# A search and gate stage of a PEER layer: compares that read their counting numbers from a PSUM bank, parts turned one round later, tables stored by groups

## The chip, the cores and the metric

The kernel runs on one core of a Trainium2 chip. The metric is the device time of one execution in microseconds; the time before is the median of three runs.

## The reference, cut to what matters

The kernel computes a deep block (a recurrent and an attention layer with memory attention and MLPs, then an RWKV layer with convolution) that ends in a PEER layer: 512 tokens, each of which picks 16 of 16,384 experts for each of 8 heads. Only this last layer is touched.

```python
q = (h2 @ peer_wq).reshape(bsz, seq, PEER_HEADS, PEER_QDIM)          # 8 heads x 256
s1 = jnp.einsum('bshd,hnd->bshn', q[..., :half], peer_k1)            # 128 keys
s2 = jnp.einsum('bshd,hnd->bshn', q[..., half:], peer_k2)
v1, i1 = lax.top_k(s1, PEER_TOPK)                                    # 16 best
v2, i2 = lax.top_k(s2, PEER_TOPK)
cand = (v1[..., :, None] + v2[..., None, :]).reshape(bsz, seq, PEER_HEADS, 256)
sc, ci = lax.top_k(cand, PEER_TOPK)
experts = (jnp.take_along_axis(i1, ci // PEER_TOPK, axis=-1) * PEER_NKEYS
           + jnp.take_along_axis(i2, ci % PEER_TOPK, axis=-1))
gates = jax.nn.softmax(sc, axis=-1)
# for every token t and its 128 experts k:
z = jnp.einsum('td,tkd->tk', hb, peer_u[experts])
act = jax.nn.gelu(z, approximate=False) * gates
y2 = jnp.einsum('tk,tkd->td', act, peer_v[experts])
```

## The kernel before

The first 128 tokens are done by gathered rows of `peer_u` and `peer_v` (GpSimd issues the gathers, VectorE does the dot products and sums); for the other 384 tokens all 16,384 experts are computed densely, and a gate table that is zero but for the chosen experts multiplies the hidden values. The dense first product (128 "early tiles" of 24 matmuls each) fills TensorE while VectorE searches the top 16 of four rounds of 128 tokens. After each of the rounds 1 to 3 TensorE transposes the round's parts (two key numbers and the gate value), so that the next stage has tokens as columns. In the gate stage 48 steps of 8 tokens build two one-hot tiles by comparing the numbers 0 to 127 with a key number; TensorE multiplies them into gate blocks, which ScalarE copies to a stage and SyncE writes to a DRAM table, with some more early tiles in between. Six early tiles (the tail) stand between the last gate block and the second product; then 32 expert groups follow, each loading its early and its gate table (768 KB each), multiplying them on VectorE, and multiplying the result with `peer_v` on TensorE, while VectorE also sums the gathered `peer_v` rows. Every engine runs its own program in order, so a wait that is written ahead of other work holds that work too.

Of the kernel before, what the change touches and what calls it, by code (L numbers as in the profile page):

```python
# [14 lines left out]
P = 128  # L15
T = 512
D = 1024
CT = D // P
TT = T // P
# [44 lines left out]
ROUND_TILES = (18, 27, 27, 27)  # L64
TAIL_TILES = 6
ROUND_DOTS = 32
# [10 lines left out]
for _name, _n in COLUMNS:  # L77
# [3 lines left out]
SCRATCH = {  # L81
    "gate_table": (WIDE // STAGE_TOKENS, NKEYS, NKEYS * STAGE_TOKENS),
    "early_table": (EXPERT_TILES, P, WIDE),
    "memory_k": (2, CT, P, M),
# [167 lines left out]
def build(nc, dram, out, gate_table, early_table, memory_k, memory_v):  # L252
    ctx = ExitStack()
    with ctx:
# [2394 lines left out]
        u_rows = [place(f"rows_y{j}", 12288 + 2048 + j * D, D) for j in range(2)] + near  # L2649
        v_rows = [place(f"rows_arena{j}", A + 12288 + j * D, D) for j in range(5)] + near  # L2650
        V_FIRST = len(v_rows)
# [4 lines left out]
        rings += [hots, early]  # L2656
        HOTS = range(P // HOT, T // HOT)
        LAST_GATE = 2 * HOTS[-1] + 1
        MIDDLE_TILES = EXPERT_TILES - sum(ROUND_TILES) - TAIL_TILES
# [35 lines left out]
        def sp_early():  # L2695
            for k in range(EXPERT_TILES):
                g, c = k // GROUP, k % GROUP
                sp_loads(load_at["chunk", early_unit(k) // 2] + 3)
                sp.wait_ge(at("gelu", g, c))
                sp.do.dma_start(early_table[k], early.tile(g, c)).then_inc(*sp.land(f"early_written{k % 5}", g, c))  # L2700
                yield
# [9 lines left out]
        def u_due(t):  # L2711
# [7 lines left out]
            return U_RING + 1 + (TT - 1) * ROUND_DOTS + MIDDLE_DOTS * (t - searched) // MIDDLE_TILES  # L2719

        def acc_bank(tk, half):
            return 2 + 3 * half + tk - 1

        def pe_peer():
# [4 lines left out]
            for j in range(2):  # L2729
                bank, empty = banks.take_at(j, "own_rows", j)  # L2730
                pe.wait_ge(empty)
                for i in range(4):
                    o, c = bank[:, i * P:(i + 1) * P], 4 * j + i
                    pe.do.matmul(o, h_hi[:, c, 0:P].bitcast(F32), identity, start=True, stop=False)
                    last = pe.do.matmul(o, h_lo[:, c, 0:P].bitcast(F32), identity, start=False, stop=True)
                last.then_inc(*pe.sig("own_rows", j))
            ahead = early_product()

            def scores(tk):
# [11 lines left out]
            for tk in range(TT):  # L2751
                fill(ahead, 4)
                if tk < TT - 1:
                    scores(tk + 1)
                fill(ahead, ROUND_TILES[tk] - 4)
                if tk:
                    bank, empty = banks.take("peer_turned", tk)
                    pe.wait_ge(empty, at("gate_soft", tk))
                    for j in range(3):
                        last = pe.do.transpose(bank[:, j * P:(j + 1) * P], parts3[:, j * HK:(j + 1) * HK], identity)  # L2760
                    last.then_inc(*pe.sig("peer_turned", tk))
                    banks.give(("peer_turned", tk), ("peer_turned_copy", tk))
            for m in HOTS:
# [11 lines left out]
                fill(ahead, shared_out(MIDDLE_TILES, m))  # L2775
            run(ahead)
            pe_experts()
            pe_block_end("block1")
# [52 lines left out]
        def act_peer():  # L2831
# [11 lines left out]
            scores(0)  # L2843
            g3 = parts3[:, 2 * HK:3 * HK]
            for tk in range(TT):
                fill(ahead, 4)
                if tk < TT - 1:
                    scores(tk + 1)
                fill(ahead, ROUND_TILES[tk] - 4)
                act.wait_ge(at("best_centered", tk))  # L2850
                act.do.activation(g3, g3, ACT.Exp).then_inc(*act.sig("best_exp", tk))
                if tk:
                    act.wait_ge(at("peer_turned", tk))
                    act.do.copy(turned3[:, :, tk * P:(tk + 1) * P], banks.tile("peer_turned", tk)[:, 0:3 * P]
                                .rearrange("p (k t) -> p k t", k=3)).then_inc(*act.sig("peer_turned_copy", tk))
            for m in range(HOTS[0], HOTS[-1] + 2):
                if m <= HOTS[-1]:
                    act.wait_ge(at("hot", m), at("peer_turned_copy", TT - 1))
                    for t in range(4, HOT):
                        key1 = hots.tile(m)[:, 1, t, :]  # L2860
                        act.do.activation(key1, key1, ACT.Identity, scale=turned3[:, 2, HOT * m + t:HOT * m + t + 1]
                                          ).then_inc(*act.sig("hot_scaled_act", m))
# [34 lines left out]
        def act_expert_loads(n):  # L2897

            act.wait_ge([early_written(n, c) for c in range(GROUP)],
                        at("hidden_low", PM, n - 2, GROUP - 1) if n > 1 else at("gate", LAST_GATE))  # L2900
            act.do.dma_start(lates[n % 2], early_table[n * GROUP:(n + 1) * GROUP].rearrange("c p t -> p c t")
                             ).then_inc(*act.land(f"lates_landed{n % 2}", n))
            act.wait_ge(table_written(N_BLOCKS - 2), table_written(N_BLOCKS - 1))
            act.do.dma_start(gates[n % 2].rearrange("p b a t -> p b (a t)"), gate_table.rearrange("b p n -> p b n")
                             [:, :, n * GROUP * STAGE_TOKENS:(n + 1) * GROUP * STAGE_TOKENS]
                             ).then_inc(*act.land(f"gates_landed{n % 2}", n))
# [34 lines left out]
        def dve_peer():  # L2941
# [3 lines left out]
            for tk in range(TT):  # L2945
                dve_search(tk, dots if tk else iter(()))
            numbers = counter.unsqueeze(1).to_broadcast([P, HOT, P])
            for m in HOTS:
                hot, empty = hots.take(m)
                dve.wait_ge(empty, at("peer_turned_copy", TT - 1))  # L2950
                side = [turned3[:, k, HOT * m:HOT * (m + 1)].unsqueeze(2).to_broadcast([P, HOT, P]) for k in range(3)]
# [11 lines left out]
            for n in range(EXPERT_GROUPS):  # L2963
                hi, lo = wide_hidden[n % 2]
                for c in range(GROUP + 1):
# [5 lines left out]
                    if c:  # L2971
                        dve.wait_ge(at("hidden_high", PM, n, c - 1))
                        dve.do.tensor_tensor(lo[:, c - 1, :], lates[n % 2][:, c - 1, :], hi[:, c - 1, :].bitcast(F32),
                                             ALU.subtract).then_inc(*dve.sig("hidden_low", PM, n, c - 1))
                fill(rows, HK // EXPERT_GROUPS)
            for c in range(CT):
# [3 lines left out]
        def dve_search(tk, dots):  # L2980
            work = works[tk % 2]
            sc = work.rearrange("p (g n) -> p g n", g=NQ)
            for g in range(NQ):
                dve.wait_ge(at("peer_scored", tk, g // 4), at("peer_turned_copy", tk - 1) if tk > 1 else None)
                dve_top16(sc[:, g, :], top_v[:, g, :], idx[:, g * TOPK:(g + 1) * TOPK], ("dve_step",))
                fill(dots)
# [41 lines left out]
            pk = work.rearrange("p (n i) -> p n i", i=TOPK)  # L3028
            ti = top_i.rearrange("p (h s) k -> p h s k", s=2)
            for side in range(2):  # L3030
                dve.wait_ge(dve.last)
                dve.do.tensor_tensor(pk, half_f[:, side * HK:(side + 1) * HK].unsqueeze(2).to_broadcast([P, HK, TOPK]),
                                     counter[:, 0:TOPK].unsqueeze(1).to_broadcast([P, HK, TOPK]), ALU.is_equal
                                     ).then_inc(*dve.sig("dve_step"))
                dve.wait_ge(dve.last)
                for hd in range(PEER_HEADS):
                    pv = pk[:, hd * TOPK:(hd + 1) * TOPK, :]
                    dve.do.tensor_tensor(pv, pv, ti[:, hd, side, :].unsqueeze(1).to_broadcast([P, TOPK, TOPK]), ALU.mult  # L3038
                                         ).then_inc(*dve.sig("dve_step"))
                    if hd % 2:  # L3040
                        fill(dots)
                dve.wait_ge(dve.last)
                dve.do.tensor_reduce(parts3[:, side * HK:(side + 1) * HK], pk, AX.X, ALU.add
# [5 lines left out]
            if tk == 0:  # L3049
                dve_own_experts()  # L3050
            dve.wait_ge(at("best_exp", tk))
            dve.do.tensor_reduce(soft_total, g3, AX.X, ALU.add).then_inc(*dve.sig("dve_step"))
# [38 lines left out]
        def pool_peer():  # L3091
# [9 lines left out]
            rows = pool_v_rows()  # L3101
            fill(rows, V_FIRST)
            for n in range(EXPERT_GROUPS):
                for i in range(4):
                    pool_split(min(2 * W["P", "down", n][0] + i + AHEAD, 2 * len(chunks) - 1))
                    fill(rows)
            run(rows)

        def sp_peer():
            ahead = sp_early()  # L3110
            fill(ahead, sum(ROUND_TILES))
            for m in HOTS:
                n = 2 * m + 1
                block, t4 = staged_at(n)
                if t4 + 4 == STAGE_TOKENS:
                    sp.wait_ge(at("gate_staged", n))
                    sp.do.dma_start(gate_table[block], stages[block % 2].rearrange("p a t -> p (a t)")
                                    ).then_inc(*sp.land(f"gate_table_written{block % 2}", block))
# [122 lines left out]
```

## Time and profile before

| What | us |
|---|---|
| median of 3 runs | 3677.94 (3677.23 to 3688.01) |
| the profiled execution, its time | 3687.16 |
| its span in the trace | 3685.9 |
| TensorE busy in the span | 3273.2 (89%) |
| VectorE busy | 2310.7 (63%) |
| GpSimd busy | 1726.7 (47%) |
| ScalarE busy | 1438.1 (39%) |

In the profiled execution the four search rounds lie roughly between 2370 and 2835 us, the gate stage between 2840 and 3050 us, the tail up to about 3095 us, and the expert groups between about 3110 and 3605 us. Shares over the whole span say little on this change, which acts from 2370 us on; stretches are read instead. In the rows, PE is TensorE, DVE is VectorE, ACT is ScalarE, POOL is GpSimd, PEld a weight load of TensorE, and L2953 is line 2953 of the kernel before.

### The profile page before, as it was taken

How to read it: one execution, taken by the hardware profiler on the slowest of the kernel's cores; microseconds unless marked ns; L12 is line 12 of the kernel's file. 1: busy time of each engine (PE TensorE's matmuls, PEld its weight loads, DVE VectorE, ACT ScalarE, POOL GpSimd, SP SyncE). 2: the span in 40 equal slices, each digit the busy share in tenths (PEclk: the TensorE clock that was granted, in tenths of full speed). 3: DMA queues.
4: the chain of work that ended last, by engine and by line, in shares of the span. 5: the costliest groups of instructions: out<-in, count | busy, mean ns of one | idle time of the engine just before them, and what ended most of it. 6: DMA issues, size and time to landing. Idle time of an engine off the chain costs nothing.

```text
span 3685.9 us, 47845 instructions
## 1 busy us (share of the span) xinstructions
PE 3273.2 (89%) x18419; PEld 2768.8 (75%) x18419; DVE 2310.7 (63%) x3744; ACT 1438.1 (39%) x2272; POOL 1726.7 (47%) x930
## 2 busy tenths in 40 slices
PE   6987888999999888999797858998998888999996
PEld 6876667888776676888576735898988887887784
DVE  4275647555544647522586684379899994787675
ACT  4544433223433434233453144233334663333333
POOL 6742323444321323444333022467876555887782
PEclk9998999999999999999898679999999999999998
DMA  5520213444221213423120002268876777999992
GB/s 195 173 70 19 87 58 114 139 147 142 92 63 46 92 58 115 137 92 103 66 70 7 2 30 73 91 231 288 293 284 237 271 266 277 348 346 340 340 339 99
DMA packets 313426, 575.31 MB, mean 156 GB/s; under 512 B 13296, under 2 KB 240624, under 8 KB 295280
## 3 DMA queue, kind: packets, MB, share of 16 engines
q1 hardware_dynamic: 204208, 369.13, 28.8%
q0 software_dynamic: 42432, 152.78, 11.5%
q10 hardware_dynamic: 66560, 50.34, 4.5%
q8 instruction: 148, 2.42, 0.3%
q14 instruction: 78, 0.64, 0.1%
HBM read 515.57 MB, written 56.62 MB: 155 GB/s over the span
## 4 chain that ended last, share of the span: by engine, by line
PE 55%; DVE 20%; POOL 10%; issue 9%; ACT 3%; DMA 2%; POOLq 0%; DVEq 0%; SPq 0%; ACTq 0%
PE bank L463 12%; PE bank L464 12%; PE bank L465 12%; POOL split_low L449 7%; PE twin L463 3%; PE twin L464 3%; PE twin L465 3%; DVE arena L2953 2%; PE bank L544 2%; DVE arena_rw L2260 2%; DVE arena L2952 1%; DVE rows_near L2925 1%; POOL rows_arena L3086 1%; DVE arena L2955 1%; DVE arena L3038 1%
## 5 line engine op out<-in xcount | busy, mean ns | idle before, releaser
L449 POOL TENSOR_TENSOR split_low<-weights,split_high 128x1024 fp32r<-128x1024 f32 x554 | 1366.0, 2471 | 1631.7 <-ACT split_high L441 1628.0
L463 PE MATMUL bank<-normed_high,split_high 128*128 128x384 f32 (+1 forms) x1992 | 736.2, 370 | 40.5 <-issue 23.3
L464 PE MATMUL bank<-normed_low,split_high 128*128 128x384 f32 (+1 forms) x1992 | 726.3, 365 | 0.0
L465 PE MATMUL bank<-normed_high,split_low 128*128 128x384 f32 (+1 forms) x1992 | 725.7, 364 | 0.0
L441 ACT CAST split_high<-weights 128x1024 fp32r<-128x1024 f32 x554 | 568.6, 1045 | 302.1 <-PE bank L465 153.0
L463 PEld LDWEIGHTS bank<-normed_high,split_high 128*128 128x128 f32 x1992 | 379.8, 191 | 86.9 <-issue 45.3
L464 PEld LDWEIGHTS bank<-normed_low,split_high 128*128 128x128 f32 x1992 | 379.6, 191 | 39.4 <-issue 1.7
L465 PEld LDWEIGHTS bank<-normed_high,split_low 128*128 128x128 f32 x1992 | 378.6, 190 | 39.8
L463 PE MATMUL bank<-split_high,wide_hidden_high 128*128 128x512 f32 x768 | 302.0, 393 | 32.1 <-POOL split_low L449 29.3
L464 PE MATMUL bank<-split_low,wide_hidden_high 128*128 128x512 f32 x768 | 300.1, 391 | 0.0
L465 PE MATMUL bank<-split_high,wide_hidden_low 128*128 128x512 f32 x768 | 299.9, 391 | 0.0
L463 PEld LDWEIGHTS bank<-split_high,wide_hidden_high 128*128 128x128 f32 x768 | 145.0, 189 | 69.2 <-ACT split_high L441 33.2
L2879 ACT CAST wide_hidden_high<-lates 128x384 fp32r<-128x384 f32 x128 | 65.3, 514 | 316.2 <-DVE lates L2969 265.1
L2690 ACT ACTIVATE branch<-bank 128x384 f32<-128x384 f32 x128 | 62.9, 492 | 306.9 <-PE bank L465 304.1
L463 PE MATMUL twin<-normed_high,split_high 128*128 128x512 f32 x360 | 148.8, 413 | 29.4 <-issue 15.5
L465 PEld LDWEIGHTS bank<-split_high,wide_hidden_low 128*128 128x128 f32 x768 | 144.9, 189 | 30.3
L464 PEld LDWEIGHTS bank<-split_low,wide_hidden_high 128*128 128x128 f32 x768 | 145.1, 189 | 29.5
L2969 DVE TENSOR_TENSOR lates<-lates,gates 128x384 f32<-128x384 f32 x128 | 116.5, 930 | 80.9 <-DMA gates<-gate_table 80.6
L1529 DVE SCALAR_TENSOR_TENSOR tmp<-weights,scalars,tmp 128x256 f32<-128x256 f32 x168 | 161.7, 962 | 5.1
L463 PE MATMUL bank<-hidden_high,split_high 128*128 128x512 f32 x384 | 150.3, 391 | 0.0
L465 PE MATMUL bank<-hidden_high,split_low 128*128 128x512 f32 x384 | 149.5, 389 | 0.0
L464 PE MATMUL bank<-hidden_low,split_high 128*128 128x512 f32 x384 | 149.4, 389 | 0.0
(625 smaller groups left out, 6543.4 us busy)
## 6 DMA issues: line engine op xcount, KB each, us to landing
weights<-in_w_ff SPq DMA_DIRECT2D x64, 1024.0 KB
weights<-in_peer_u SPq DMA_DIRECT2D x64, 1024.0 KB
weights<-in_peer_v SPq DMA_DIRECT2D x64, 1024.0 KB
weights<-in_cond_w SPq DMA_DIRECT2D x24, 1024.0 KB
early_table<-branch SPq DMA_DIRECT2D x128, 192.0 KB
gate_table<-arena SPq DMA_DIRECT2D x12, 2048.0 KB, 7.7
lates<-early_table ACTq DMA_DIRECT2D x32, 768.0 KB, 9.1
gates<-gate_table ACTq DMA_DIRECT2D x32, 768.0 KB
```

The source lines that it names most:

```text
L441: act.do.copy(unit_tiles(u)[0], raw_unit(u)).then_inc(*act.sig("split_high", u))
L449: pool.do.tensor_tensor(lo, raw_unit(u), hi.bitcast(F32), ALU.subtract).then_inc(*pool.sig("split_low", u))
L463: pe.do.matmul(o, ah, bh, start=first, stop=False)
L464: pe.do.matmul(o, ah, bl, start=False, stop=False)
L465: return pe.do.matmul(o, al, bh, start=False, stop=last)
L544: pe.do.matmul(banks.tile("sum", norm)[:, 0:n], matrix, rhs, start=i == 0, stop=i == count - 1).then_inc(*pe.sig("summed", norm, i))
L1529: dve.do.scalar_tensor_tensor(out=total, in0=wt[:, a, :], scalar=g_act[:, CT + a:CT + a + 1], in1=total, op0=ALU.mult, op1=ALU.add).then_i ...
L2260: dve.do.scalar_tensor_tensor(out=conv[:, c, :], in0=src, scalar=wc, in1=conv[:, c, :], op0=ALU.mult, op1=ALU.add).then_inc(*dve.sig("conv ...
L2690: act.do.activation(s, banks.tile("product", ("early", g), c)[:, 0:WIDE], ACT.Gelu).then_inc(*act.sig("gelu", g, c))
L2879: act.do.copy(wide_hidden[n % 2][0][:, c, :], lates[n % 2][:, c, :]).then_inc(*act.sig("hidden_high", PM, n, c))
L2953: dve.do.tensor_tensor(hot[:, 0], numbers, side[1], ALU.is_equal).then_inc(*dve.sig("dve_step"))
L2969: dve.do.tensor_tensor(s, s, gates[n % 2][:, :, c, :], ALU.mult).then_inc(*dve.sig("gated_hidden", n, c))
```

## The change

The counting numbers 0 to 127 are copied by one matmul with the identity into PSUM bank 7, which is held until the expert groups; the compares of the search and of the gate stage read them there instead of from SBUF. The eight multiplies by head in the search become one over all heads. The exponential of a round's gates is moved on ScalarE to the start of the next round, its sum and division on VectorE to the sixth of 16 searches of the next round, and the transposes and their copy to the tenth early tile of the next round; only the last round's are done at once, after it. The tail is three tiles instead of six, so that three more lie in the gate stage. The gate table and the early table are laid out by expert group, so that the load of a group reads contiguous words of each partition, and the write of a gate block is cut into 512-byte pieces in place of the load. Of the gathered `peer_v` rows three instead of eight are issued ahead of the expert groups, and VectorE sums none in the first group, with one more in four later ones.

```diff
-TAIL_TILES = 6
+TURN_AT = 10
+TAIL_TILES = 3
 SCRATCH = {
-    "gate_table": (WIDE // STAGE_TOKENS, NKEYS, NKEYS * STAGE_TOKENS),
-    "early_table": (EXPERT_TILES, P, WIDE),
+    "gate_table": (EXPERT_GROUPS, P, WIDE // STAGE_TOKENS, GROUP * STAGE_TOKENS),
+    "early_table": (EXPERT_GROUPS, P, GROUP * WIDE),
...
-        v_rows = [place(f"rows_arena{j}", A + 12288 + j * D, D) for j in range(5)] + near
+        v_rows = near + [place(f"rows_arena{j}", A + 12288 + j * D, D) for j in range(5)]
+        COUNTER_BANK, SOFT_AT = 7, 6
...
-                sp.do.dma_start(early_table[k], early.tile(g, c)).then_inc(*sp.land(f"early_written{k % 5}", g, c))
+                sp.do.dma_start(early_table[g][:, c * WIDE:(c + 1) * WIDE], early.tile(g, c)).then_inc(*sp.land(f"early_written{k % 5}", g, c))
+        def rows_at(n):
+            if n == 0:
+                return 0
+            return HK // EXPERT_GROUPS + (n % 8 == 4)
...
+            bank, empty = banks.take_at(COUNTER_BANK, "counter")
+            pe.wait_ge(empty)
+            pe.do.matmul(bank[:, 0:P], identity, counter, start=True, stop=True).then_inc(*pe.sig("counter_kept"))
+            banks.give(("counter",), ("hot_scaled", HOTS[-1]))
+            banks.held[COUNTER_BANK] = True
...
+            def turn(tk):
+                bank, empty = banks.take("peer_turned", tk)
+                pe.wait_ge(empty, at("gate_soft", tk))
+                for j in range(3):
+                    last = pe.do.transpose(bank[:, j * P:(j + 1) * P], parts3[:, j * HK:(j + 1) * HK], identity)
+                last.then_inc(*pe.sig("peer_turned", tk))
+                banks.give(("peer_turned", tk), ("peer_turned_copy", tk))
...
-                fill(ahead, ROUND_TILES[tk] - 4)
-                if tk:
-                    bank, empty = banks.take("peer_turned", tk)
-                    pe.wait_ge(empty, at("gate_soft", tk))
-                    for j in range(3):
-                        last = pe.do.transpose(bank[:, j * P:(j + 1) * P], parts3[:, j * HK:(j + 1) * HK], identity)
-                    last.then_inc(*pe.sig("peer_turned", tk))
-                    banks.give(("peer_turned", tk), ("peer_turned_copy", tk))
+                fill(ahead, TURN_AT - 4)
+                if tk > 1:
+                    turn(tk - 1)
+                fill(ahead, ROUND_TILES[tk] - TURN_AT)
+            turn(TT - 1)
...
             for tk in range(TT):
+                if tk:
+                    soft(tk - 1)
                 fill(ahead, 4)
                 if tk < TT - 1:
                     scores(tk + 1)
-                fill(ahead, ROUND_TILES[tk] - 4)
-                act.wait_ge(at("best_centered", tk))
-                act.do.activation(g3, g3, ACT.Exp).then_inc(*act.sig("best_exp", tk))
-                if tk:
-                    act.wait_ge(at("peer_turned", tk))
-                    act.do.copy(turned3[:, :, tk * P:(tk + 1) * P], ...)
+                fill(ahead, TURN_AT - 4)
+                if tk > 1:
+                    turned(tk - 1)
+                fill(ahead, ROUND_TILES[tk] - TURN_AT)
+            soft(TT - 1)
+            turned(TT - 1)
...
-            act.do.dma_start(lates[n % 2], early_table[n * GROUP:(n + 1) * GROUP].rearrange("c p t -> p c t")
+            act.do.dma_start(lates[n % 2].rearrange("p c t -> p (c t)"), early_table[n]
...
-            act.do.dma_start(gates[n % 2].rearrange("p b a t -> p b (a t)"), gate_table.rearrange("b p n -> p b n")
-                             [:, :, n * GROUP * STAGE_TOKENS:(n + 1) * GROUP * STAGE_TOKENS]
+            act.do.dma_start(gates[n % 2].rearrange("p b a t -> p b (a t)"), gate_table[n]
...
-            numbers = counter.unsqueeze(1).to_broadcast([P, HOT, P])
+            dve_soft(TT - 1)
+            numbers = banks.tile("counter")[:, 0:P].unsqueeze(1).to_broadcast([P, HOT, P])
+            dve.wait_ge(at("counter_kept"))
             for m in HOTS:
                 hot, empty = hots.take(m)
-                dve.wait_ge(empty, at("peer_turned_copy", TT - 1))
+                dve.wait_ge(empty, at("peer_turned_copy", m * HOT // P))
...
-                fill(rows, HK // EXPERT_GROUPS)
+                fill(rows, rows_at(n))
...
-                dve.wait_ge(at("peer_scored", tk, g // 4), at("peer_turned_copy", tk - 1) if tk > 1 else None)
+                dve.wait_ge(at("peer_scored", tk, g // 4))
+                if tk and g == SOFT_AT:
+                    dve_soft(tk - 1)
...
             for side in range(2):
-                dve.wait_ge(dve.last)
-                dve.do.tensor_tensor(pk, half_f[...].to_broadcast([P, HK, TOPK]),
-                                     counter[:, 0:TOPK].unsqueeze(1).to_broadcast([P, HK, TOPK]), ALU.is_equal
-                dve.wait_ge(dve.last)
-                for hd in range(PEER_HEADS):
-                    pv = pk[:, hd * TOPK:(hd + 1) * TOPK, :]
-                    dve.do.tensor_tensor(pv, pv, ti[:, hd, side, :].unsqueeze(1).to_broadcast([P, TOPK, TOPK]), ALU.mult
-                    if hd % 2:
-                        fill(dots)
+                dve.wait_ge(dve.last, at("counter_kept"))
+                dve.do.tensor_tensor(pk, half_f[...].to_broadcast([P, HK, TOPK]),
+                                     numbers.unsqueeze(1).to_broadcast([P, HK, TOPK]), ALU.is_equal
+                fill(dots, 2)
+                dve.wait_ge(dve.last)
+                dve.do.tensor_tensor(pk4, pk4, ti[:, :, side, :].unsqueeze(2).to_broadcast([P, PEER_HEADS, TOPK, TOPK]),
+                                     ALU.mult).then_inc(*dve.sig("dve_step"))
+                fill(dots, 2)
...
             rows = pool_v_rows()
-            fill(rows, V_FIRST)
+            fill(rows, len(near))
...
-                    fill(rows)
+                    fill(rows, 2 if 4 * n + i < V_RING - len(near) - 3 else 1)
...
-                    sp.do.dma_start(gate_table[block], stages[block % 2].rearrange("p a t -> p (a t)")
+                    sp.do.dma_start(gate_table[:, :, block, :].rearrange("g p n -> p g n"),
+                                    stages[block % 2].rearrange("p (g a) t -> p g (a t)", a=GROUP)
```

## Rows read from the trace of the kernel before

**Rows 1.** Waits of TensorE from 2350 to 3690 us: total, times, longest.

```profile
PE bank L2760 <- DVE arena L3057: 33.8, 3, 15.8
PE bank L2771 <- DVE arena L2955: 29.8, 18, 3.7
PE bank L463 <- POOL split_low L449: 29.3, 10, 13.2
```

**Rows 2.** Groups of instructions from 2350 to 3000 us, shapes apart: busy, mean.

```profile
L2953 DVE TENSOR_TENSOR arena<-const_counter,arena 128x1024 f32<-128x1024 f32 x38 | 70.0, 1841 | 0.0
L3038 DVE TENSOR_TENSOR arena<-arena 128x256 f32<-128x256 f32 x64 | 55.7, 917 | 0.3
L2952 DVE TENSOR_TENSOR arena<-const_counter,arena 128x1024 f32<-128x1024 f32 x38 | 46.1, 1213 | 1.6 <-ACT arena L2854 1.6
```

**Rows 3.** Busy time of each engine in a stretch of round 3 and one of the gate stage.

```profile
2700.00:2800.00 100.00, 94.69 (x538) 94.72 (x539) 85.13 (x276) 33.87 (x48) 79.08 (x49) 0.96 0.82 294
...
2850.00:2900.00 50.00, 42.34 (x300) 41.53 (x299) 50.00 (x48) 30.36 (x75) 26.88 (x12) 1.00 0.78 293
```

More of the change, by code:

```diff
@@ L2776, in pe_peer @@
             run(ahead)
+            banks.held[COUNTER_BANK] = False
             pe_experts()
@@ L2844, in act_peer, with soft, turned @@
             g3 = parts3[:, 2 * HK:3 * HK]
+            def soft(tk):
+                act.wait_ge(at("best_centered", tk))
+                act.do.activation(g3, g3, ACT.Exp).then_inc(*act.sig("best_exp", tk))
+            def turned(tk):
+                act.wait_ge(at("peer_turned", tk))
+                act.do.copy(turned3[:, :, tk * P:(tk + 1) * P], banks.tile("peer_turned", tk)[:, 0:3 * P]
+                            .rearrange("p (k t) -> p k t", k=3)).then_inc(*act.sig("peer_turned_copy", tk))
             for tk in range(TT):
+                if tk:
+                    soft(tk - 1)
                 fill(ahead, 4)
@@ L2848, in act_peer @@
                     scores(tk + 1)
-                fill(ahead, ROUND_TILES[tk] - 4)
-                act.wait_ge(at("best_centered", tk))
-                act.do.activation(g3, g3, ACT.Exp).then_inc(*act.sig("best_exp", tk))
-                if tk:
-                    act.wait_ge(at("peer_turned", tk))
-                    act.do.copy(turned3[:, :, tk * P:(tk + 1) * P], banks.tile("peer_turned", tk)[:, 0:3 * P]
-                                .rearrange("p (k t) -> p k t", k=3)).then_inc(*act.sig("peer_turned_copy", tk))
+                fill(ahead, TURN_AT - 4)
[4 more added lines that the diff above has]
+            turned(TT - 1)
             for m in range(HOTS[0], HOTS[-1] + 2):
                 if m <= HOTS[-1]:
-                    act.wait_ge(at("hot", m), at("peer_turned_copy", TT - 1))
+                    act.wait_ge(at("hot", m))
                     for t in range(4, HOT):
@@ L3029, in dve_search @@
             ti = top_i.rearrange("p (h s) k -> p h s k", s=2)
+            pk4, numbers = pk.rearrange("p (h k) i -> p h k i", h=PEER_HEADS), banks.tile("counter")[:, 0:TOPK]
             for side in range(2):
-                dve.wait_ge(dve.last)
-                dve.do.tensor_tensor(pk, half_f[:, side * HK:(side + 1) * HK].unsqueeze(2).to_broadcast([P, HK, TOPK]),
-                                     counter[:, 0:TOPK].unsqueeze(1).to_broadcast([P, HK, TOPK]), ALU.is_equal
-                                     ).then_inc(*dve.sig("dve_step"))
-                dve.wait_ge(dve.last)
-                for hd in range(PEER_HEADS):
-                    pv = pk[:, hd * TOPK:(hd + 1) * TOPK, :]
-                    dve.do.tensor_tensor(pv, pv, ti[:, hd, side, :].unsqueeze(1).to_broadcast([P, TOPK, TOPK]), ALU.mult
-                                         ).then_inc(*dve.sig("dve_step"))
-                    if hd % 2:
-                        fill(dots)
-                dve.wait_ge(dve.last)
+                dve.wait_ge(dve.last, at("counter_kept"))
+                dve.do.tensor_tensor(pk, half_f[:, side * HK:(side + 1) * HK].unsqueeze(2).to_broadcast([P, HK, TOPK]),
+                                     numbers.unsqueeze(1).to_broadcast([P, HK, TOPK]), ALU.is_equal
+                                     ).then_inc(*dve.sig("dve_step"))
+                fill(dots, 2)
+                dve.wait_ge(dve.last)
+                dve.do.tensor_tensor(pk4, pk4, ti[:, :, side, :].unsqueeze(2).to_broadcast([P, PEER_HEADS, TOPK, TOPK]),
+                                     ALU.mult).then_inc(*dve.sig("dve_step"))
+                fill(dots, 2)
+                dve.wait_ge(dve.last, at("peer_turned_copy", tk - 1) if tk > 1 else at("own_expert") if tk else None)
                 dve.do.tensor_reduce(parts3[:, side * HK:(side + 1) * HK], pk, AX.X, ALU.add
@@ L3050, in dve_search, with dve_soft @@
                 dve_own_experts()
+        def dve_soft(tk):
+            g3 = parts3[:, 2 * HK:3 * HK].rearrange("p (h k) -> p h k", h=PEER_HEADS)
             dve.wait_ge(at("best_exp", tk))
```

## Prediction

> Two stages bound the kernel where the change acts. In the search rounds TensorE's early tiles set the pace, but at the end of rounds 1 to 3 TensorE stands until VectorE has finished the round's gates: 33.8 us [rows 1]. In the gate stage VectorE has no free time at all (50.00 of 50 us) while TensorE is busy for 42.34 [rows 3], and TensorE waits 29.8 us there for the one-hot tiles [rows 1].
>
> Turning a round's parts inside the next round takes two of the three waits away; the last stays, perhaps 8 us, since its chain over ScalarE, VectorE and TensorE is still in line. That gives 25 us. It holds only if VectorE's rounds become shorter than TensorE's: VectorE is busy 85.13 of 100 us there [rows 3], and the multiplies (55.7 us over four rounds) shrink to an estimated 25 [rows 2], so it should.
>
> In the gate stage two like compares take 1841 and 1213 ns [rows 2]; I take the excess for a wait beside GpSimd's splits that a PSUM operand escapes. Over 48 steps that is 0.63 x 48 = 30 us of VectorE. TensorE then binds: its 29.8 us of waits [rows 1] largely go, and three tiles come in from the tail, which loses as much. Net 22 us.
>
> Behind it TensorE stands up to 13.2 us for a split [rows 1] as the first groups' tables load; fewer rows ahead and contiguous loads may give 5 us, a shorter tail takes some back. The expert groups themselves are TensorE's and stay. Sum: 25 + 22 + 5 = 52 us.
>
> The strongest way to the other side: ScalarE now waits for a round's search before the next round's tiles, so that TensorE stalls with it, and the shorter tail lays the 512-byte table writes bare; with compares no shorter the time would be about 3695 us.
>
> I predict 3626 us, 8 times in 10 between 3598 and 3657 us; chances: faster 0.94, same 0.03, slower 0.03.

## The result, and the profile after

The changed kernel takes 3600.22 us (median of 4 runs, 3596.64 to 3600.99) against 3681.49 us: the ratio is 0.9778, with a 95% interval of 0.9764 to 0.9793, so some 81 us are gone. The profiled execution spans 3599.4 us against 3685.9 us, 86.5 us less.

TensorE's waits from 2350 us on, the view of [rows 1], in the changed kernel (total, times, longest). A split makes two parts of a weight tile: ScalarE casts it to the high part, GpSimd subtracts that to get the low part (split_low).

```profile
PE bank L464 <- POOL split_low L450: 7.0, 5, 2.5
...
PE bank L2756 <- DVE arena L3092: 3.2, 1, 3.2
...
PE bank L2789 <- DVE arena L2985: 2.2, 1, 2.2
```

The three kinds of wait that took 92.9 us together take 12.4. One wait of another kind, for VectorE's product at the start of the expert groups, grew from 2.9 to 6.1 us. Instructions from 2350 to 3000 us, shapes apart, the view of [rows 2]: L2982 and L2983 are the two compares of a gate step, L2985 the multiply behind them (it was L2955), L3070 the one multiply of the search that stands for eight.

```profile
L2982 DVE TENSOR_TENSOR arena<-bank,arena 128x1024 f32<-128x1024 f32 x48 | 58.2, 1213 | 0.0
L2983 DVE TENSOR_TENSOR arena<-bank,arena 128x1024 f32<-128x1024 f32 x48 | 58.0, 1208 | 0.0
L2985 DVE TENSOR_TENSOR arena<-arena 128x512 f32<-128x512 f32 x47 | 56.4, 1201 | 0.0
...
L3070 DVE TENSOR_TENSOR arena<-arena 128x2048 f32<-128x2048 f32 x8 | 29.4, 3677 | 0.3
```

Busy time by stretch, the view of [rows 3], again from the last search round and the gate stage:

```profile
2700.00:2800.00 100.00, 100.00 (x580) 99.96 (x579) 89.10 (x243) 34.69 (x49) 87.89 (x53) 1.00 0.90 321
...
2850.00:2900.00 50.00, 49.33 (x356) 48.85 (x355) 50.00 (x52) 35.35 (x86) 25.32 (x16) 1.00 0.96 314
```

TensorE has no free time left in the round. In the gate stage VectorE is still full, and TensorE now nearly so.

The stages can be cut by the first and last starts of a few instructions. Of the kernel before, the first rows of the views of these lines: the scores (L2746), the first compare of a gate step (L2952), the gate matmuls (L2771) and the first expert matmul with the loaded tables (L463).

```profile
L2746 PE MATMUL bank<-arena x128: 272/275/275, 2363.4 to 2600.4; 128*128 128x128 f32 x128
L2952 DVE TENSOR_TENSOR arena<-const_counter,arena x48: 1209/1212/1226, 2830.2 to 3046.2; 128x1024 f32<-128x1024 f32 x48
L2771 PE MATMUL bank<-arena x768: 272/275/553, 2833.3 to 3053.5; 128*128 128x128 f32 x192
L463 PE MATMUL bank<-split_high,wide_hidden_high x768: 387/389/767, 3085.8 to 3646.3; 128*128 128x512 f32 x192
```

The same four of the changed kernel:

```profile
L2767 PE MATMUL bank<-arena x128: 272/275/275, 2369.7 to 2591.6; 128*128 128x128 f32 x128
L2982 DVE TENSOR_TENSOR arena<-bank,arena x48: 1207/1214/1220, 2803.6 to 2998.2; 128x1024 f32<-128x1024 f32 x48
L2789 PE MATMUL bank<-arena x768: 272/275/553, 2806.7 to 3005.0; 128*128 128x128 f32 x192
L464 PE MATMUL bank<-split_high,wide_hidden_high x768: 389/389/766, 3028.0 to 3561.6; 128*128 128x512 f32 x192
```

From these, and the same views of the kernels run below, in us (search rounds: first score to first compare of the gate stage; gate stage: to the start of the last gate matmul; tail: to the first expert matmul; expert groups: to the start of the last such matmul):

| Kernel | search rounds | gate stage | tail | sum of the three | expert groups |
|---|---|---|---|---|---|
| before | 466.8 | 223.3 | 32.3 | 722.4 | 560.5 |
| changed | 433.9 | 201.4 | 23.0 | 658.3 | 533.6 |
| numbers read from SBUF again | 436.2 | 229.8 | 22.8 | 688.8 | 533.4 |
| parts turned at the end of their round again | 449.5 | 196.2 | 22.9 | 668.6 | 533.0 |
| eight multiplies again | 445.3 | 196.5 | 23.1 | 664.9 | 533.0 |
| the last two together | 462.0 | 201.0 | 22.8 | 685.8 | 533.2 |
| tables laid out as before | 433.6 | 201.6 | 22.5 | 657.7 | 554.2 |
| gathered rows as before | 433.6 | 201.6 | 22.7 | 657.9 | 538.2 |

The tail and the expert groups, where a kernel shares them with the changed kernel, come out within 0.6 us, and so do the rounds and the gate stage of the two kernels in the last rows, so differences of a few us between stages can be read. The gate stage is less steady: in the two kernels where one change to the search rounds is undone alone, it is 4.9 and 5.2 us shorter, although its own code is the same. By the rows above, the expert groups of the kernel before run from 3086 to 3646 us, not to about 3605 us. The 86.5 us are 32.9 (rounds), 21.9 (gate stage, though three more tiles lie in it), 9.3 (tail), 26.9 (expert groups) and 1.8 (behind them), less 6.3 by which the first score came later. That last part is spread: in the kernels of the table that share all the code ahead of it with the changed kernel, the first score starts anywhere from 2364 to 2373 us.

### The profile page after: what moved, and what is told of

The parts are those of the page before. It is cut to its first block, busy times and chain, and to the rows that moved or that the text cites. A ratio compares the mean times of both kernels' runs of the same rounds, so it can differ in the third digit from the quotient of the medians.

```text
span 3599.4 us, 47796 instructions
## 1 busy us (share of the span) xinstructions
PE 3259.9 (91%) x18421; PEld 2761.3 (77%) x18421; DVE 2294.1 (64%) x3688; ACT 1441.3 (40%) x2272; POOL 1714.5 (48%) x930
## 3 DMA queue, kind: packets, MB, share of 16 engines
q0 software_dynamic: 42432, 152.78, 11.9%
## 4 chain that ended last, share of the span: by engine, by line
PE 70%; DVE 18%; issue 4%; ACT 4%; POOL 2%; DMA 1%; POOLq 0%; DVEq 0%; SPq 0%; ACTq 0%
PE bank L464 17%; PE bank L466 17%; PE bank L465 17%; PE twin L464 3%; PE twin L465 3%; PE twin L466 3%; POOL split_low L450 2%; PE bank L545 2%; DVE arena_rw L2261 2%; DVE arena L2982 1%; DVE arena L2985 1%; DVE arena L2983 1%; DVE rows_near L2953 1%; PE bank L1791 1%; PE bank L1767 1%
## 5 line engine op out<-in xcount | busy, mean ns | idle before, releaser
L2999 DVE TENSOR_TENSOR lates<-lates,gates 128x384 f32<-128x384 f32 x128 | 166.9, 1324 | 41.6 <-DMA gates<-gate_table 41.4
L464 PE MATMUL twin<-normed_high,split_high 128*128 128x512 f32 x360 | 149.1, 414 | 29.4 <-issue 15.5
L2908 ACT CAST wide_hidden_high<-lates 128x384 fp32r<-128x384 f32 x128 | 65.7, 514 | 229.2 <-DVE lates L2999 162.5
L1530 DVE SCALAR_TENSOR_TENSOR tmp<-weights,scalars,tmp 128x256 f32<-128x256 f32 x168 | 153.8, 915 | 5.1
## 6 DMA issues: line engine op xcount, KB each, us to landing
gates<-gate_table ACTq DMA_DIRECT2D x32, 768.0 KB, 12.5
```

The lines of the kernel that those rows point to most:

```text
L464: pe.do.matmul(o, ah, bh, start=first, stop=False)
L1530: dve.do.scalar_tensor_tensor(out=total, in0=wt[:, a, :], scalar=g_act[:, CT + a:CT + a + 1], in1=total, op0=ALU.mult, op1=ALU.add).then_i ...
L2908: act.do.copy(wide_hidden[n % 2][0][:, c, :], lates[n % 2][:, c, :]).then_inc(*act.sig("hidden_high", PM, n, c))
L2999: dve.do.tensor_tensor(s, s, gates[n % 2][:, :, c, :], ALU.mult).then_inc(*dve.sig("gated_hidden", n, c))
```

## The experiments

Each kernel is the changed one with something undone. They were timed in two later sessions, in which the kernel before took 3682.34 and 3679.82 us (medians of 7), so a difference of 1 or 2 us from the 3600.22 us of the changed kernel says nothing.

**Numbers from SBUF.**

```diff
-            numbers = banks.tile("counter")[:, 0:P].unsqueeze(1).to_broadcast([P, HOT, P])
+            numbers = counter.unsqueeze(1).to_broadcast([P, HOT, P])
...
-            pk4, numbers = pk.rearrange(...), banks.tile("counter")[:, 0:TOPK]
+            pk4, numbers = pk.rearrange(...), counter[:, 0:TOPK]
```

> The changed kernel with one thing undone: all compares read the numbers 0 to 127 from SBUF again (bank 7 is still filled and held). Theory 1, the PSUM operand is what lets a compare run without standing beside GpSimd's splits: the second compare of a gate step goes from 1208 ns back towards 1841 ns, VectorE takes about 0.6 x 48 = 30 us more in the gate stage, TensorE's waits for one-hot tiles come back, and the time rises by 20 to 35 us. Rival, the compares are short because the order of the work changed and GpSimd stands elsewhere: they stay near 1210 ns and the time stays within 5 us.

Measured: 3627.34 us (ratio to before 0.9848, 0.9825 to 0.9871), 27 us more. The gate stage alone is 28.4 us longer. From 2380 to 3025 us, shapes apart:

```profile
L2983 DVE TENSOR_TENSOR arena<-const_counter,arena 128x1024 f32<-128x1024 f32 x46 | 84.1, 1828 | 0.0
...
L2982 DVE TENSOR_TENSOR arena<-const_counter,arena 128x1024 f32<-128x1024 f32 x47 | 59.6, 1268 | 0.0
L2985 DVE TENSOR_TENSOR arena<-arena 128x512 f32<-128x512 f32 x46 | 50.7, 1103 | 0.0
```

The second compare is back at 1828 ns; TensorE's waits for one-hot tiles come back with 23.6 us. Over 48 steps the two compares cost (1828 - 1208 + 1268 - 1213) x 48 = 32 us more and the multiply behind them about 5 us less, which is the 28 us of the stage. Theory 1 holds, the rival falls. The search's own compares hardly count: the rounds are 2.3 us longer.

**Parts turned at the end of their round.**

```diff
-                fill(ahead, TURN_AT - 4)
-                if tk > 1:
-                    turn(tk - 1)
-                fill(ahead, ROUND_TILES[tk] - TURN_AT)
-            turn(TT - 1)
+                fill(ahead, ROUND_TILES[tk] - 4)
+                if tk:
+                    turn(tk)
```

ScalarE's exponential and copy and VectorE's sum and division go back to the end of the round in the same way.

> The changed kernel with one thing undone: a round's exponential, sum, division, transposes and copy stand at the end of the round again. Theory 1, the move of this chain behind other work is what took TensorE's waits of 33.8 us away: they come back as three waits of 7 to 11 us, and the time rises by 20 to 30 us. Rival, VectorE's shorter rounds (one multiply for eight, PSUM compares) would have taken them away alone: VectorE is done before TensorE ends its tiles, the waits are under 10 us in all, and the time rises by under 8 us.

Measured: 3608.8 us (0.9811, 0.9786 to 0.9837), 8.6 us more; the intervals overlap, but each of its runs is longer than each of the changed kernel's. The rounds are 15.6 us longer and the gate stage 5.2 us shorter, which leaves 10.3 us up to the expert groups. TensorE's waits, from 2350 to 3620 us:

```profile
PE bank L2756 <- DVE arena L3084: 17.3, 3, 10.8
```

Three waits are back, but with half of the 33.8 us of [rows 1]. Neither theory's size holds: the move is worth 15.6 us in the rounds, and the other half of the waits had gone with VectorE's shorter rounds.

The gate stage is shorter because the multiply behind the compares, which VectorE runs in each of its steps, is held less. First the gate stage of the changed kernel, then of this one (L2979 is the same multiply):

```profile
L2985 DVE TENSOR_TENSOR arena<-arena 128x512 f32<-128x512 f32 x48 | 57.1, 1190 | 0.0
```

```profile
L2979 DVE TENSOR_TENSOR arena<-arena 128x512 f32<-128x512 f32 x48 | 42.8, 893 | 0.0
```

That is 14 us of VectorE's time in a stage that VectorE fills in the changed kernel. Why the multiply was held less here was not tested.

**Eight multiplies.**

```diff
-                dve.do.tensor_tensor(pk4, pk4, ti[:, :, side, :].unsqueeze(2).to_broadcast([P, PEER_HEADS, TOPK, TOPK]),
-                                     ALU.mult).then_inc(*dve.sig("dve_step"))
-                fill(dots, 2)
+                for hd in range(PEER_HEADS):
+                    pv = pk[:, hd * TOPK:(hd + 1) * TOPK, :]
+                    dve.do.tensor_tensor(pv, pv, ti[:, hd, side, :].unsqueeze(1).to_broadcast([P, TOPK, TOPK]), ALU.mult
+                                         ).then_inc(*dve.sig("dve_step"))
+                    if hd % 4 == 3:
+                        fill(dots)
```

> The changed kernel with one thing undone: the multiply over all heads in the search is eight multiplies by head again (55.7 us over the four rounds before, 29.4 us in the changed kernel, so about 20 us more on VectorE in rounds 1 to 3, where VectorE was idle for 21.5 of 300 us). Theory 1, with the parts turned one round later VectorE's time is hidden as long as it fits: TensorE's wait stays at one of under 8 us, the search rounds grow by under 6 us and the time by as much. Rival, VectorE sets the length of the rounds again: the rounds grow by 12 to 20 us, with TensorE waiting for parts in each.

Measured: 3605.65 us (0.9801, 0.9778 to 0.9823), 5.4 us more, with an interval that overlaps that of the changed kernel; the rounds are 11.4 us longer, the gate stage 4.9 us shorter, with the multiply behind the compares at 895 ns here too. TensorE's waits from 2350 to 2850 us:

```profile
PE bank L464 <- POOL split_low L450: 9.2, 4, 5.5
PE bank L2756 <- DVE arena L3095: 5.9, 1, 5.9
```

TensorE waits once for parts, as theory 1 says, yet it now also waits for splits: ScalarE stands 20.4 us at the start of the rounds for VectorE's search (7.6 us in the changed kernel), and the splits behind that wait come late. In the longest case ScalarE stood 15.1 us until 2581.7, its next split began at 2581.9, GpSimd's half of it at 2583.0, and TensorE, which stood 5.5 us for it, went on at 2585.5. The result lies between the two theories.

**Both of them.** The two edits above together.

> The changed kernel with two things undone: the parts are turned at the end of their round, and the multiplies are by head. With the turning alone put back, the rounds took 449.5 us (first score to first compare of the gate stage), 433.9 us in the changed kernel and 466.8 us before. Theory 1, the 17.3 us that the rounds kept with the turning put back are the shorter multiplies, laid bare at the end of each round: with both undone the rounds take 463 to 470 us and TensorE waits about 34 us for gates. Rival, the rounds kept them from something else (PSUM compares of the search, more GpSimd time free): they stay under 456 us.

Measured: 3626.18 us (0.9853, 0.9831 to 0.9876), 26 us more; the rounds take 462.0 us, 1 us under the range of theory 1 and 6 us above the rival's bound. TensorE's waits:

```profile
PE bank L2756 <- DVE arena L3087: 30.0, 3, 18.2
```

Undone alone, the two cost 10.3 and 6.6 us up to the first expert matmul; undone together 27.5 us. It looks as if either hid what the other would lay bare, but the stages say otherwise: in the rounds they cost 15.6 and 11.4 us alone and 28.1 us together, so there they simply add. The difference lies in the gate stage, which was 5.2 and 4.9 us shorter in the single cases and is 0.4 us shorter here, with the multiply at 1179 ns.

**Tables laid out as before.**

```diff
-    "gate_table": (EXPERT_GROUPS, P, WIDE // STAGE_TOKENS, GROUP * STAGE_TOKENS),
-    "early_table": (EXPERT_GROUPS, P, GROUP * WIDE),
+    "gate_table": (WIDE // STAGE_TOKENS, NKEYS, NKEYS * STAGE_TOKENS),
+    "early_table": (EXPERT_TILES, P, WIDE),
```

The writes and loads go back to their forms of before with it.

> The changed kernel with one thing undone: gate table and early table are laid out as before, so that a group's gate load is cut into 512-byte pieces again and the write of a gate block is not. This is for the 27 us by which the expert groups became shorter. Theory A, the loads of the tables were late and VectorE, ScalarE and through them the splits waited for them: VectorE's wait for gate loads goes from 41 back towards 81 us, TensorE's waits for splits from 7 back to 20 to 30 us, and the time rises by 15 to 25 us. Rival B, the eight gathered rows that GpSimd issued ahead of its first splits, and the row sums in the first group, cost the time: the tables give under 5 us.

Measured: 3622.72 us (0.9835, 0.9812 to 0.9858), 22.5 us more, with 20.6 us in the expert groups. VectorE's wait for gate loads is 116.0 us, more than the 80.6 us before, and TensorE's wait for splits is back (18.8 of the 21.8 us lie in the expert groups):

```profile
PE bank L464 <- POOL split_low L450: 21.8, 14, 9.0
```

Theory A holds. The early table and the gate table were not undone apart, so which of them counts for how much stays open.

**Gathered rows as before.**

```diff
-        v_rows = near + [place(f"rows_arena{j}", A + 12288 + j * D, D) for j in range(5)]
+        v_rows = [place(f"rows_arena{j}", A + 12288 + j * D, D) for j in range(5)] + near
...
-            fill(rows, len(near))
+            fill(rows, V_FIRST)
...
-                fill(rows, rows_at(n))
+                fill(rows, HK // EXPERT_GROUPS)
...
-                    fill(rows, 2 if 4 * n + i < V_RING - len(near) - 3 else 1)
+                    fill(rows)
```

> The changed kernel with one thing undone: eight gathered rows are issued ahead of the expert groups, one behind each split, and VectorE sums four rows in every group, the first too. Theory A (late table loads made the expert groups long): under 5 us. Rival B (the rows held up GpSimd's first splits and loaded the DMA queues when the first tables were to come): TensorE's wait for a split at the start of the expert groups comes back with 10 us or more, and the time rises by 10 to 25 us.

Measured: 3602.18 us (0.9785, 0.9764 to 0.9806), 2 us more, within the intervals; the expert groups take 4.6 us more, and TensorE's longest wait for a split is 6.0 us (2.5 us in the changed kernel). Rival B falls: the rows were not what made the expert groups long. VectorE's wait for gate loads, though, is 0.5 us here, while VectorE now stands 99 us for the gathered rows, so that wait by itself does not measure what the expert groups lose.

## Why the prediction was right in its direction and its time 26 us too high

The forecast was 3626 us, a gain of 52 us in three terms: 25 us from the search rounds, 22 from the gate stage (where one-hot tiles are built by compares and multiplied into a gate table) with the tail of early tiles behind it, and 5 from the start of the expert groups (the second product), which themselves would stay. Measured were 3600.22 us, a gain of 81 us, and by stages 32.9, 31.2 and 26.9 us. The mechanisms of the first two terms are the ones that the runs show, each undersized; the expert groups were misread. All the misses point the same way, and the time came out 2 us above the lower end of the stated range of 3598 to 3657 us.

**The main cause of the outcome.** Three things share the gain in nearly equal parts, each shown by undoing it: reading the counting numbers from SBUF again cost 27 us, turning the parts at the end of their round together with eight multiplies in place of one cost 26 us, and the old layout of the two tables cost 22.5 us. These sum to 76 of the 81 us. The old order of the gathered rows cost 2 us, which is within the noise; the shorter tail was not undone alone.

**The compares escape GpSimd with a PSUM operand: right.** The counting numbers were put into PSUM so that a compare would not have to wait beside GpSimd's splits of the weights. The second compare of a gate step (one of 48, of 8 tokens each) went from 1841 to 1208 ns, and back to 1828 ns with the numbers in SBUF. The time line shows how it was held. The kernel before, VectorE and then GpSimd (start, duration):

```profile
2980.55 1.21 DVE L2952 TENSOR_TENSOR arena<-const_counter,arena 128x1024 f32<-128x1024 f32 x1
2981.69 3.37 DVE L2953 TENSOR_TENSOR arena<-const_counter,arena 128x1024 f32<-128x1024 f32 x1
```

```profile
2981.05 2.93 POOL L449 TENSOR_TENSOR split_low<-weights,split_high 128x1024 fp32r<-128x1024 f32 x1 [2.49 <-ACT split_high L441]
```

The split begins during the first compare and ends at 2983.98; the second compare, begun at 2981.69, ends at 2985.06, 1.08 us behind the split, a little less than the 1.21 us of a free compare: it stood until the split was nearly done and only then ran. The split is stretched as well, 2.93 us against 2.38 us for one that starts beside the PSUM compares of the changed kernel:

```profile
2955.83 1.21 DVE L2983 TENSOR_TENSOR arena<-bank,arena 128x1024 f32<-128x1024 f32 x1
2956.97 2.30 DVE L2985 TENSOR_TENSOR arena<-arena 128x512 f32<-128x512 f32 x1
```

```profile
2956.35 2.38 POOL L450 TENSOR_TENSOR split_low<-weights,split_high 128x1024 fp32r<-128x1024 f32 x1 [4.75 <-ACT split_high L442]
```

Here the compare runs its 1.21 us beside the split, and the multiply behind it, with both operands in SBUF, is now the one that stands: it ends at 2959.27, 0.54 us behind the split. The Trainium skill, SBUF — State Buffer, section "Who interferes with whom", says that a VectorE instruction with two SBUF inputs contends with a GpSimd instruction that reads SBUF, that one with at most one SBUF input, outside the 2-port perf modes, doesn't, and that the port pair which the two engines share is an exclusive lock. The trace agrees, with 1.08 us and 0.54 us behind the split's end.

**What the gate stage gave: right mechanism, undersized, and the limit afterwards was wrong.** The forecast took 22 us net, with TensorE as the limit afterwards. The stage shrank by 21.9 us although three more tiles lie in it, and the tail by 9.3 us, so 31.2 us. The forecast booked the tail's three tiles as lost on one side and gained on the other, and counted only a part of TensorE's 29.8 us of waits for one-hot tiles; of these 27.6 us went. The remaining 3.6 us were not taken apart. And TensorE isn't the limit: over the gate stage of the changed kernel VectorE is busy for all of 190 us and TensorE for 186.48,

```profile
2810.00:3000.00 190.00, 186.48 (x1319) 184.54 (x1319) 190.00 (x199) 134.64 (x322) 90.12 (x52) 1.00 0.90 285
```

because nearly a third of what the compares no longer wait is waited by the multiply behind them: over all 48 steps its mean went from 994 to 1190 ns, 9 us, while the second compare fell from 1892 to 1208 ns, 33 us. How often the splits meet the multiply isn't fixed. With the parts turned at the end of their round again, and likewise with eight multiplies in the search again, the multiply took 893 and 895 ns, VectorE was busy for 185 us of 196 and stood 4 us for TensorE, and the gate stage was 5 us shorter still: there TensorE, busy for 193 us, was the limit, as forecast. What shifts the splits was not tested.

**Parts turned inside the next round: right mechanism, and the condition was the point.** A round's parts (key numbers and gate values of 128 tokens) are transposed on TensorE, which had to wait for VectorE at the end of three rounds. The forecast gave 25 us, two of three waits gone and some 8 us left for the last, if VectorE's rounds became shorter than TensorE's. The waits went from 33.8 to 3.2 us, and the rounds became 32.9 us shorter. TensorE's own busy time there fell too, from 432.5 to 427.6 us for the same tiles, and the granted clock over the rounds was 0.97 of the upper level (2.4 GHz) before, when TensorE stood up to 15.8 us at a time, and 1.00 in the changed kernel. The forecast had no term for that. The condition was real: with the turning left in its new place and eight multiplies, ScalarE stood 20.4 us for the search at the start of the rounds, TensorE 9.2 us for the splits behind it, and the rounds were 11.4 us longer. That is the danger which the forecast named for the other side (ScalarE waits for a search ahead of the next tiles, and TensorE with it); with the one multiply, 29.4 us for the 55.7 of eight (estimated: 25), it stays at 7.6 us on ScalarE and 3.3 us of TensorE's waits for splits. With the parts turned at the end again TensorE waited 17.3 us for them, with eight multiplies also back 30.0 us. The two changes add: undone alone they made the rounds 15.6 and 11.4 us longer, together 28.1 us. The other half of the danger, 512-byte table writes laid bare by a shorter tail, didn't show: a write landed in 9.8 us (median) against 7.7 us, and the tail is 9.3 us shorter.

**The expert groups would stay: wrong.** This is the step that failed. They were read as TensorE's own, with only the 13.2 us at their start put down as a wait, of which 5 us might go. They became 26.9 us shorter, and with the old table layout alone 20.6 us of it were lost again. TensorE's waits at the start of the groups, for splits and for VectorE's product, fell from 16.1 to 9.9 us, about as forecast; but they were 9.0 us with the old layout of the tables and 11.9 us with the old order of the rows, so what shortened the start is not shown, and it was not the contiguous loads. The larger loss lay behind the start, where TensorE stood nine more times for splits, 16.1 us in all: none of these waits is left in the changed kernel, and 15.4 us of them came back with the old layout. TensorE was busy for 98% of the time there. A busy share hides this loss, a count of the matmuls shows it. A stretch of 300 us in the middle of the expert groups, first before, then in the changed kernel, then in the changed kernel with the old layout of the tables:

```profile
3200.00:3500.00 300.00, 293.19 (x1280) 238.89 (x1280) 219.80 (x216) 106.84 (x144) 241.13 (x143) 1.00 0.97 341
```

```profile
3100.00:3400.00 300.00, 300.00 (x1325) 248.43 (x1324) 250.08 (x223) 111.07 (x147) 254.77 (x149) 1.00 0.95 354
```

```profile
3150.00:3450.00 300.00, 294.28 (x1285) 239.95 (x1284) 224.45 (x218) 106.70 (x144) 242.20 (x143) 1.00 0.97 342
```

1325 matmuls against 1280 in the same time at a granted clock of 1.00 (the upper level, 2.4 GHz) is 3.5% more. The wait goes along a chain of engines that work in order: VectorE waits for the gate load, ScalarE for VectorE's product, the splits that stand behind that on ScalarE come late, GpSimd's half of the split after them, and TensorE at the end. The longest such case in the kernel with the old layout of the tables shows it (start, duration, and in brackets the wait ahead of it):

```profile
3086.96 1.03 DVE L3000 TENSOR_TENSOR lates<-lates,gates 128x384 f32<-128x384 f32 x2 [17.80 <-DMA gates<-gate_table]
```

```profile
3087.55 0.51 ACT L2908 CAST wide_hidden_high<-lates 128x384 fp32r<-128x384 f32 x1 [19.70 <-DVE lates L3000]
```

```profile
3091.67 2.36 POOL L450 TENSOR_TENSOR split_low<-weights,split_high 128x1024 fp32r<-128x1024 f32 x1 [10.37 <-ACT split_high L442]
```

```profile
3094.18 0.77 PE L464 MATMUL bank<-split_high,wide_hidden_high 128*128 128x512 f32 x1 [8.99 <-POOL split_low L450]
```

Over the expert groups VectorE's wait was 80.6 us in the kernel before, ScalarE's 265.1, GpSimd's 98.3 and TensorE's 29.3 us; in the changed kernel they are 41.4, 162.5, 53.4 and 3.8 us. Only the last of these counts as lost time: with the old order of the rows ScalarE stood 239.6 us, and the groups were just 4.6 us longer. The median gate load took 12.9 us to land with the old layout and 12.5 us in the changed kernel, but the longest 29.0 us against 14.8, so it is the slowest loads that differ. What the loads cost the DMA engines can be read from the queue that they use (q10), over the same stretch of 420 us, before and then changed (packets, MB, share of the time of 16 engines):

```profile
q10 hardware_dynamic: 53153, 39.91, 31.0%
```

```profile
q10 hardware_dynamic: 7387, 40.38, 25.9%
```

About the same bytes in a seventh of the packets take 0.64% per MB against 0.78%, while all engines together are 95 to 97% busy; with the old layout alone put back it is 0.78% again (30.6% for 39.32 MB). Half of the bytes of the old layout come in 512-byte pieces (gate table) and half in pieces of 1536 bytes (early table), and the rows don't tell the two apart. The Trainium skill, DMA: Bandwidth & Descriptors, section "Specifications", puts the least transfer for line rate at 512 B. By the rows above, loads of such and larger pieces were still dearer than contiguous ones, so here the measurement decides. The Trainium skill, DMA: Bandwidth & Descriptors, section "Why small descriptors are slow (HBM only)", tells of a fixed overhead for each packet. The trace agrees in direction, with 0.78 against 0.64% per MB.

## What to carry to other kernels

A stage in which TensorE is busy 98% may still lose some per cent: compare its count of matmuls in a stretch with the best stretch at the same clock, and follow a small wait back through the engines that work in order, here to table loads that came in pieces of 512 and 1536 bytes. Lay a DRAM table out for the side that reads it on the critical path, and let the write, which had time to spare, take the small pieces. Before two changes are said to hide each other, split the time by stages. Turning the parts a round later and the one multiply cost 10 and 7 us when undone singly and 27 us together, up to the expert groups; in the rounds on which they act it is 15.6 and 11.4 against 28.1 us, so they add, and the rest is a later stage that happened to run 5 us shorter in the single cases.

## What was not expected of the hardware

Of the two like compares in the kernel before, only the second was ever held beside a split: all 48 of the first took 1209 to 1226 ns, the second up to 3422 ns. In the time line the splits start while the first one runs. This is no fixed order: in the changed kernel with the numbers in SBUF again the first was held too, up to 3794 ns; what sets it was not tested. The held wait also moves: once the compares were out of the way, the next VectorE instruction with two operands in SBUF took nearly a third of it, though not always: in two kernels that differ only in the search ahead it was held less than before the change (893 and 895 ns, against 994 before and 1190 in the changed kernel). An operand in PSUM for this multiply too was not tried.
